# Which engine makes the low parts of the attention weights: GpSimd for 30 units of a head's 33

**Profile.** How to read it: one execution, slowest core, us unless ns; L and a number is a source line. 1 busy time by engine, 2 the same in 40 slices (tenths; PEclk the granted TensorE clock), 3 DMA queues, 4 the chain that set the end, 5 groups by cost and what they waited for, 6 DMA issues and landing times. The chain is left out here.

```text
span 3523.9 us, 67021 instructions
## 1 busy us (share of the span) xinstructions
PE 3331.6 (95%) x27384; PEld 2223.5 (63%) x27384; DVE 2220.2 (63%) x4055; ACT 2056.3 (58%) x3284; POOL 744.0 (21%) x441
## 2 busy tenths in 40 slices
PE   7999999989999899789986899999999999999899
PEld 3444544468888688668774555665666566666687
DVE  5544554348777655564434688888788878877444
ACT  5544454456676522344445777777777777777511
POOL 0000000010100000000016644444444444444200
PEclk8999999999999999899998999999999999999999
DMA  5453231356865344113346211111122211111233
GB/s 229 141 125 126 96 120 66 95 115 123 164 116 101 113 142 128 62 51 126 114 134 173 76 39 42 39 39 39 39 50 46 53 40 39 39 39 56 91 137 108
DMA packets 342633, 322.95 MB, mean 92 GB/s; under 512 B 212727, under 2 KB 292607, under 8 KB 334743
## 3 DMA queue, kind: packets, MB, share of 16 engines
q1 hardware_dynamic: 331552, 310.90, 32.1%
q10 hardware_dynamic: 10775, 7.77, 1.1%
HBM read 207.04 MB, written 118.18 MB: 92 GB/s over the span
## 5 line engine op out<-in xcount | busy, mean ns | idle before, releaser
L2098 PE MATMUL ml_scores<-ml_q,ml_k 97*128 97x512 f16 (+1 forms) x3168 | 785.0, 376 | 4.8 <-DVE ml_turned L2373 4.8
L2307 DVE TENSOR_REDUCE ml_peaks<-ml_aux 128x1 f32<-128x512 f32 x1024 | 669.0, 685 | 112.1 <-PE ml_aux L2098 104.0
L2256 ACT ACTIVATE ml_p_hi<-ml_scores 128x1024 f16<-128x1024 f32 (+1 forms) x528 | 534.1, 1012 | 300.8 <-PE ml_scores L2098 293.0
L2075 POOL TENSOR_TENSOR ml_p_lo<-ml_p_f,ml_p_hi 128x1024 f16<-128x1024 f32 x256 | 545.5, 2131 | 715.4 <-ACT ml_p_f L2257 715.4
L2257 ACT ACTIVATE ml_p_f<-ml_scores 128x1024 f32<-128x1024 f32 (+1 forms) x528 | 530.9, 1005 | 0.0
L2098 PEld LDWEIGHTS ml_scores<-ml_q,ml_k 97*128 97x128 f16 x3168 | 293.1, 97 | 284.8 <-issue 7.6
L2098 PE MATMUL ml_aux<-ml_k,ml_q 96*128 96x512 f16 (+1 forms) x1056 | 399.4, 381 | 42.8 <-DVE ml_peaks L2307 34.5
L2329 DVE TENSOR_TENSOR ml_p_lo<-ml_p_f,ml_p_hi 128x1024 f16<-128x1024 f32 (+1 forms) x272 | 351.0, 1291 | 128.3 <-ACT ml_p_f L2257 121.3
L810 DVE SCALAR_TENSOR_TENSOR pr_x_lo<-hT,mod_x_scale,pr_x_hi 128x512 f16<-128x512 f32 (+1 forms) x280 | 193.8, 696 | 299.9 <-ACT pr_x_hi L790 299.0
L2194 PE MATMUL ml_out_ps<-ml_v,ml_p_hi 128*128 128x65 f16 x4096 | 381.2, 193 | 1.4
L2195 PE MATMUL ml_out_ps<-ml_v,ml_p_hi 128*128 128x64 f16 x4096 | 379.1, 191 | 0.0
(11 more groups left out here) (286 smaller groups left out, 5660.0 us busy)
## 6 DMA issues: line engine op xcount, KB each, us to landing
late_w<-in_ada_w SPq DMA_DIRECT2D x32, 512.0 KB, 3.9
pr_w_raw<-in_ev_w SPq DMA_DIRECT2D x6, 2048.0 KB, 9.4
o_raw<-mixT SPq DMA_DIRECT2D x18, 512.0 KB, 4.6
x<-o_x SPq DMA_DIRECT2D x18, 512.0 KB, 3.1
gate_rows<-gt_result SPq DMA_DIRECT2D x36, 256.0 KB, 2.9
v<-gt_heads SPq DMA_DIRECT2D x36, 256.0 KB, 2.0
ml_k<-k SPq DMA_DIRECT2D x16, 576.0 KB, 5.3
ml_v<-v SPq DMA_DIRECT2D x16, 576.0 KB, 5.4
```

The source lines that it names most:

```text
L2075: nc.gpsimd.tensor_tensor(p_lo[:, u % 3, 0:w], p_f[:, u % 2, 0:w], p_hi[:, u % 3, 0:w], ALU.subtract).then_inc(lo_pool, 1)
L2098: return nc.tensor.matmul(dst, lhsT, rhs, start=start, stop=stop)
L2256: nc.scalar.activation(p_hi[:, u % 3, 0:w], src[:, 0:w], ACT.Exp).then_inc(exp_done, 1)
L2307: nc.vector.reduce_max(peaks[:, 4 * t + c:4 * t + c + 1], src[:], AX.X).then_inc(peak_done, 1)
```

**Starting point.**

| | before |
|---|---|
| median time | 3528.7 us |
| profiled execution, its own time | 3525.7 us |
| its span in the profile | 3523.9 us |
| TensorE matmuls, busy | 3331.6 us (95%) |
| VectorE busy | 2220.2 us (63%) |
| ScalarE busy | 2056.3 us (58%) |
| GpSimd busy | 744.0 us (21%) |

**Task.**

```python
def block(args):
    qn_b, qp_b = args
    s = (jnp.einsum('bqhd,bkhd->bhqk', qn_b, k_nope)
         + jnp.einsum('bqhd,bkd->bhqk', qp_b, k_pe)).astype(jnp.float32)
    p = jax.nn.softmax(s, axis=-1).astype(v.dtype)
    return jnp.einsum('bhqk,bkhd->bqhd', p, v)
```

**Modification.** The list that says which units of a head GpSimd takes had the odd ones, 16 of 33. It now has all but unit 0, unit 3 and unit 32, which is 30 of 33. VectorE takes the rest; the counts in the waits follow from the list.

```diff
-    BY_POOL = [n % 2 == 1 for n in range(NU)]
+    BY_POOL = [n not in (0, 3, NU - 1) for n in range(NU)]
     pool_until = lambda u: (u + 1) // NU * sum(BY_POOL) + sum(BY_POOL[:(u + 1) % NU])
     vec_until = lambda u: u + 1 - pool_until(u)
```

**Estimate beforehand.** The prediction took TensorE to bound the attention loop: about 9 us of its waits regained, less 1.5 us for GpSimd's lateness, about 7.5 us saved, giving 3521 us, 8 times in 10 between 3510 and 3532 us.

**Outcome.** The edit saved 0.6% of the run time.

The kernel now takes 3507.7 us (median of 4 runs, 3506.01 to 3509.72) against 3528.67 us before (median of 4 runs): 21.0 us less, ratio 0.994 with a 95% interval of 0.9928 to 0.9953.

What follows compares the result with a forecast made beforehand.

Steps and rivals of the forecast that it cites:

- TensorE bounds the loop: Attention loop: TensorE sets the time, busy 295.78 of 300 us at full clock; only its waits count.
- The wait named: TensorE waiting for the peak reductions in the attention loop: 13.6 us in the stretch, about 15.5 us over all 16 heads.
- half of it or a little more back: Moving the mid-head subtractions off VectorE regains 8 to 10 us of TensorE's wait for the peak reductions.
- unit 3 stays on VectorE: Unit 3's subtraction was said to remain on VectorE beside the other gate products, limiting the regained wait to 8 to 10 us.
- a gate product on GpSimd holds a subtraction on VectorE up: Attention loop: beside GpSimd's gate product a VectorE subtraction took 1.97 us, standing ahead of a peak reduction.
- GpSimd's lateness: After the mid-head gate product, low parts come late; charged 0.1 us a head, 1 to 2 us in all.
- the slower course: If room is smaller, GpSimd's whole 1.05 us stalls TensorE each head: 17 us against 7.5 gained, 3538 us; slower 0.14.

**Why the prediction had the direction right and the size wrong.**

The main cause: in a head of the kernel before TensorE stood still three times, 0.26 + 0.53 + 0.79 = 1.58 us, because VectorE made a low part (units 4, 20, 28) ahead of the peak reductions that free TensorE's two buffers. With these three low parts alone on GpSimd the kernel took 3503.9 us against 3527.5 us; with the rest of the change made but these three left on VectorE, 3536.4 us. The rest of the change (12 more units to GpSimd, unit 3 from GpSimd to VectorE) gains nothing and costs a little: the heads are 80.86 us apart with it and 80.72 us without. "Steps" below are the times from the start of one unit's first exponential to that of the next.

- That TensorE bounds the loop and that only its waits count was right. In 300 us of the loop it went from 295.78 to 299.41 us busy, and VectorE's 54 us of relief there brought nothing by itself.
- The wait named was the right one: TensorE for the peak reductions. But its size was read too small. I took the idle time before the peak matmuls, 13.6 us for 14 heads, which is 0.97 us a head and 15.5 us in all; the steps show 1.58 us a head. The ends of matmuls are modelled in the profile, and here the rows of the matmuls before a stall cover its first part. The waits of the kernel before, from 2100 to 3260 us, say so:

```profile
PEld ml_aux L2098 <- DVE ml_peaks L2307: 30.4, 42, 0.9
...
PE ml_aux L2098 <- DVE ml_peaks L2307: 13.6, 28, 0.6
```

  The weight loads (PEld) waited 42 times, three per head, the matmuls by the profile only 28 times. The wait after unit 5 is wholly hidden: the weight load shows 0.59 us of it and the matmul behind it none, in the kernel before:

```profile
2569.84 0.10 PEld L2098 LDWEIGHTS ml_aux<-ml_k,ml_q 96*128 96x128 f16 x1 [0.59 <-DVE ml_peaks L2307]
2569.84 0.39 PE L2098 MATMUL ml_aux<-ml_k,ml_q 96*128 96x512 f16 x1
```

  Of the stalls of 0.53 and 0.79 us the matmul rows show 0.35 and 0.62 us. The loss by the steps, 14 x 1.58 = 22.1 us, lies between the two sums of 13.6 and 30.4 us.
- The step that failed most was to expect "half of it or a little more back", 8 to 10 us, as I took the waits to sit beside the gate products and one of them to be left in place by unit 3. All three waits went. The largest, half of the whole, had no gate product near: it was the only turn with a low part on VectorE and three peak tiles. And "unit 3 stays on VectorE" was misread: unit 3 was GpSimd's before, and the change put it on VectorE. The low parts that VectorE had beside those other gate products were those of units 2 and 4, and both left; unit 3 in their place cost no wait of the reductions (the step after unit 5 is 2.69 us, against 2.95 before).
- That a gate product on GpSimd holds a subtraction on VectorE up was right: with the gate products cut to one element per partition the kernel took 3516.2 us against 3527.5 us, and the mid-head subtraction 1.22 us in place of 1.97. It is behind two of the three waits, though not behind the largest.
- GpSimd's lateness was charged at 1 to 2 us; it cost about 4 us, mostly elsewhere. After the mid-head gate product its 1 us was absorbed in the first 15 heads, as forecast: the steps after units 20 and 22 are the same as before. In the last head it was not. From unit 16 on that head has no peak tiles, its units are as short as a low part on GpSimd (2.13 us), TensorE waited 1.25 us, and the step after unit 21 grew by 1.39 us: this is the slower course that the prediction named, in one head of 16. (Its 3538 us counts the 1.5 us of lateness twice; 17 us lost and 9 gained make 3536.7 us.) The step after unit 3 grew by 0.16 us in nearly every head, 2.7 us in the first 15, because ScalarE now waits 0.48 us for unit 2's low part from GpSimd, where it waited 0.34 us for VectorE's; in the kernel after:

```profile
2552.61 2.13 POOL L2075 TENSOR_TENSOR ml_p_lo<-ml_p_f,ml_p_hi 128x1024 f16<-128x1024 f32 x1 [0.34 <-ACT ml_p_f L2257]
...
2554.86 1.02 ACT L2256 ACTIVATE ml_p_hi<-ml_scores 128x1024 f16<-128x1024 f32 x1 [0.48 <-POOL ml_p_lo L2075]
```

- The sum by what the steps show: 23.5 us gained in the first 15 heads, less 2.7 us after unit 3, less 0.9 us in two heads that took 81.50 and 81.12 us instead of 80.86, less 2.1 us in the last head: 17.8 us, against 18.0 us by which the loop got shorter in the profiled executions. The medians differ by 21.0 us. The profiled execution of the kernel before was 3.0 us faster than its median, which fits the rest; where its other executions spent these 3 us no trace shows.

**What to carry to other kernels.**

When one engine is busy 98% of the time and a helper engine looks too busy, don't count the helper's load; find the few places where its program order puts long work ahead of short work that frees a buffer of the bound engine, and move only that work. Compare the start-to-start times of a repeating instruction step by step over a whole round of the loop: three steps of 33 were the whole gain here. Look at the first and the last round by themselves: here the last one lost 2.1 us where the others gained 1.4. The idle time before the matmuls understated the stalls here (13.6 us for 22.1) and the waits of their weight loads overstated them (30.4 us), but these showed a stall that the matmul rows hid.

**What the runs showed of the hardware.**

A subtraction on VectorE that reads two operands from SBUF and an instruction on GpSimd that reads SBUF do not overlap freely; the one that starts later waits for the other. Before, the mid-head gate product started first and kept its 1.27 us, until 2608.43, while the subtraction took 1.97 us and ended at 2609.51, 1.08 us later. Alone it takes 1.23 us. In the kernel after, beside unit 3:

```profile
2554.40 1.42 DVE L2329 TENSOR_TENSOR ml_p_lo<-ml_p_f,ml_p_hi 128x1024 f16<-128x1024 f32 x1 [2.81 <-ACT ml_p_f L2257]
2554.70 2.67 POOL L2083 TENSOR_TENSOR ml_mixed<-ml_mixed,ml_gate 128x512 f32<-128x512 f32 x2
```

Here the subtraction started while GpSimd's low part of unit 2 ran, until 2554.74, and ended at 2555.82, again 1.08 us later. The two gate products behind it need 2.67 us, where before they took 1.27 and 0.45 us. With the gate product cut to one element per partition, one that started 0.24 us after a subtraction took 1.17 us in place of 0.19 and ended at 2568.57, when the subtraction had ended at 2568.52. The reductions, which read PSUM, showed nothing of the kind: 685 ns on average before and 689 ns after, with GpSimd busy nearly twice as long.

The Trainium skill, "SBUF — State Buffer", section "Who interferes with whom", says that a VectorE instruction with two SBUF inputs contends with a GpSimd instruction that reads SBUF. By the same section of the Trainium skill, one with at most one SBUF input does not, outside VectorE's two-port modes. The Trainium skill, same page, section "SBUF: two separate sides", says that the one that starts first gets the shared ports for its whole instruction and the other is blocked. This case's traces agree with all three, with the numbers just given.

In heads 10 and 11 (counted from 0) of the profiled run after, the loop lost a further 0.64 and 0.26 us, both in the step after unit 16: there the weight loads of the scores waited 0.8 and 0.4 us for the transfer of the peak row into `ml_q`, the row that the second query group needs. The last head waited 0.9 us in the same way. With only the three low parts moved this happened in heads 10 and 15, and with the units shared out as before and the gate products cut short in heads 1, 5 and 6, so it does not hang on this change alone. Why these transfers came late is open.
